# Conditioning rows on TensorE: 24 slabs as moving operand in four column quadrants instead of VectorE dot products

## The chip, the cores and the metric

The kernel runs on all 8 cores of one Trainium2 chip. Each core computes 256 of the 2048 tokens, and no core talks to another. The metric is the device time in microseconds of the slowest core; lower is better.

## The reference

One decoder layer is computed in float32. What matters here is the conditioning: `c` has 1024 numbers, `ada_w` is 1024 x 6144, and its six outputs shift, scale and gate the two halves of the layer.

```python
c_act = jax.nn.silu(c)
mod = c_act @ ada_w[l] + ada_b[l]
sh1, sc1, gt1, sh2, sc2, gt2 = jnp.split(mod, N_MOD, axis=-1)
h = modulate(rms_norm(x, norm1_g[l]), sh1, sc1)
proj = h @ w_in[l]                      # q, k, v, gates, conv inputs
...                                     # gated linear attention; GLU and a 31-tap conv
x = x + gt1[:, None, :] * y
h = modulate(rms_norm(x, norm2_g[l]), sh2, sc2)
...                                     # up-projection, 3-tap conv, SwiGLU
x = x + gt2[:, None, :] * ((jax.nn.silu(z_gate) * z_val) @ w_down[l])
```

`sh1` and `sc1` are needed from the start. `gt1`, `sh2` and `sc2`, which are columns 2048 to 5119 of `ada_w`, are needed only after the attention. `gt2` is needed at the very end.

## The kernel before

The program is written by hand, engine by engine, with semaphores; each engine does its instructions in the order in which they are written.

**Prefix.** A core needs the attention state that the tokens before its own have left. It computes it from 1792 earlier tokens in `NPRE` = 14 blocks of 128. The 14 passes of this loop fill the time from about 20 to 165 us. In pass n TensorE does, in this order: `prefix_ka(n)`, 24 matmuls in three split products (rows `wk_hi`, `wk_lo`); `prefix_decay(n-1)`, two float32 matmuls of 256 columns (L519, L521) into the left half of PSUM bank 7; `prefix_state(n-2)`, 24 matmuls (rows `km_hi`, `km_lo`), with a transpose (L574) in their middle; and a float32 matmul with 17 rows (L584, "z" below). ScalarE copies, squares and exponentiates; VectorE makes the low parts of the split slabs (`w_lo`, L1073), the keys (L1139, L1119, L1127) and the log decay `la` (L1168), on which the next L521 waits.

**The ring.** Every weight or token slab is 128 x 1024 float32 (512 KB) and goes through one ring of `NR` = 8 buffers `raw`. `STREAM` lists the slabs. SyncE issues the loads in that order, and before entry e it waits until entry e-8 has been used. In the prefix the list repeats: a token slab twice (`xt` transposed, `x` plain), then two slabs of `ada`.

**Conditioning rows.** Slabs 16 to 39 of `ada` are `gt1`, `sh2`, `sc2`. `mod_tile(m)` on VectorE multiplies such a slab by `c_row` and sums along the row (L1087), which gives 128 of the 3072 numbers. Passes 2 to 13 do two of them each: one between the keys (L1119) and the next `w_lo`, one after `la` (L1168). After the loop `mod_sums(16, 24)` adds `ada_b` in one instruction (L1093), and three more make `scale2` and two masked copies.

**After the prefix.** TensorE projects `ug0`, `uv0` and `a0` (24 matmuls each) with two blocks of `prefix_state` between them, then computes the decay of the core's own tokens (`zt`, L592) and `k1` (L597), then projects `ug1`, `uv1` and so on. VectorE splits `uv0` and `a0` (L1073), multiplies `uv0` by its gate (`glu(0)`, L1185), does 16 of the 121 tap steps of the convolution (`taps(16)`, L1202 and L1204), splits `ug1`, `uv1`, `ug2`, does 10 more taps, and goes on in this way until the attention's scores at about 265 us.

Of the kernel before, what the change touches and what calls it, by code (L numbers as in the profile page):

```python
# [68 lines left out]

C_ID, C_TRI, C_CEN, C_MASK, C_SCAN, NCONST = 0, P, 2 * P, 3 * P, 4 * P, 4 * P + OUTW  # L70

# [14 lines left out]
STREAM = [("ada", KD), SLABS[0]] + [("ada", m) for k in range(1, KD) for m in (KD + k, k - 1)] + [SLABS[1], ("ada", KD - 1)]  # L86
_ada = list(range(16, 40))
for _s in range(2, len(SLABS)):
    STREAM.append(SLABS[_s])
    if _s % 2 and 5 <= _s < NPS:  # L90
        STREAM += [("ada", m) for m in _ada[:2]]
        _ada = _ada[2:]
    if SLABS[_s][0] == "down" and 1 <= SLABS[_s][1] <= 8:
        STREAM.append(("ada", 39 + SLABS[_s][1]))
# [44 lines left out]
for _n in (SLABS[NPS:NPS + 3] + [("zt", 0), ("zt", 1), ("k1", 0)] + SLABS[NPS + 3:SLAB["v", 0]]  # L139
# [15 lines left out]
    "kv_done o_done o_sq o_scaled oss_ready o_ln o_rstd o_gated o_hi o_lo gate_in gate_ready "  # L155
    "cent_done cent_sq cent_out var_done gn_ln gn_rstd gn_done gn_silu pin_hi pin_lo pw_out p_hi p_lo "
    "y_added sq2 sq2_sum ms2_done ln2 rstd2 x2 h2 x2_pool edge h2_hi h2_lo scale2_ready "
# [4 lines left out]
def build(nc, a):  # L162
    with ExitStack() as ctx:
        def sb(name, shape, dt=F32):
            return ctx.enter_context(nc.sbuf_tensor(name, shape, dt))
# [145 lines left out]
        def _(sp):  # L311
# [6 lines left out]
            for e, name in enumerate(STREAM):  # L318
                if e == 1:
                    load(wk.rearrange("p k n -> p (k n)"), a["wk"], "wk_in")  # L320
                if e >= NR:
                    old = STREAM[e - NR]
                    if old[0] == "ada":
                        sp.wait_ge(*mod_at(old[1]))
                    else:
                        sp.wait_ge(*lo_done(SLAB[old]))
                    if old[0] == "v":
                        sp.wait_ge(sem["s0_done"], old[1] + 1)
                kind, i = name
                n = WIDTH.get(kind, 1024)  # L330
                src = {"ada": "ada", "xt": "xt", "x": "xp", "pw": "pw", "out": "wout", "gate": "wup", "val": "wup",
                       "down": "wdown", "a": "wa"}.get(kind, "win")
                row = {"q": i, "k": 2 + i, "v": 4 + i, "g": 8 + i, "uv": 12 + i, "ug": 16 + i, "val": HT + i}.get(kind, i)
                sp.dma_start(raw[e % NR][:, 0:n], a[src][row]).then_inc(raw_in[e % NR], 16)
                if e == 9:
                    load(vec[:, VEC["later"]:], a["vec"][:, VEC["later"]:], "vec_in")
                    load(alpha[:, :], a["alpha"], "alpha_in")
                if e == ENTRY["x", 2]:
                    load(const[:, C_CEN:], a["const"][:, C_CEN:], "const_in")
                    load(resid.rearrange("p k t -> p (k t)"), a["xw"], "xw_in")  # L340
# [109 lines left out]
        def _(pe):  # L450
# [72 lines left out]
            def prefix_state(n, first, last):  # L523
# [15 lines left out]
            for n in range(NPRE + 2):  # L539
# [38 lines left out]
                if n < NPRE:  # L578
# [3 lines left out]
                    else:  # L582
                        pe.wait_ge(sem["alpha_in"], 16)
                    mm(ps[6][:, 0:256], a_t[:, :], alpha[:, :], start=True, stop=True).then_inc(sem["z_done"], 1)  # L584


            pe.wait_ge(sem["alr"], 1)
            pe.wait_ge(sem["e_done"], NPRE)
            for half in range(2):
# [473 lines left out]
        def _(dve):  # L1063
# [38 lines left out]
            for k in range(KD):  # L1102
# [7 lines left out]
                splits(1)  # L1110
            left = [m for m in ADA if 16 <= m < 40]

# [17 lines left out]
            dve.wait_ge(sem["vec_in"], 32)  # L1130
            for n in range(NPRE + 1):
                if n < NPRE:
                    b = n % 2
# [29 lines left out]
                if n < NPRE:  # L1163
# [306 lines left out]
def constants():  # L1470
# [54 lines left out]
```

## Time and profile before

| what | value |
|---|---|
| three timed runs | 546.17, 547.52, 549.33 us |
| median | 547.52 us |
| profiled execution, slowest core (core 6) | span 554.5 us |
| spans of the eight cores | 540.4 to 554.5 us |
| TensorE, VectorE, ScalarE, GpSimd busy | 87%, 78%, 46%, 33% of the span |
| bytes moved by DMA | 95.25 MB, mean 172 GB/s |

The profiled execution is one execution with the profiler on; its time is its span of 554.5 us, some 7 us above the median of the timed runs. Its stages are read from it, and differences found there are added to the median. A record of a matmul lasts longer than its place in the queue, since matmuls overlap: what one costs is the distance from its start to the next one's start. A float32 matmul leaves two records.

### The profile page before, as it was taken

The numbers are of one execution on the slowest core, as the hardware profiler recorded it, in microseconds if no ns is written. First come the engines' busy times: TensorE is split into PE (matmuls) and PEld (weight loads), VectorE is DVE, ScalarE is ACT, GpSimd is POOL, SyncE is SP. The second block draws the span as 40 slices with busy tenths as digits, with TensorE's granted clock in tenths as the row PEclk, the third lists the DMA queues.
The fourth block names the chain that finished last, engine by engine and source line by source line (L and its number), as shares of the span: only waits on it lengthen the run. The fifth ranks groups of instructions, "written<-read, shape, count | busy, mean of one in ns | idle before, by whom it ended". The sixth has DMA issues, their size and how long they took to land.

```text
span 554.5 us, 9066 instructions; the slowest of 8 cores (540.4 to 554.5 us)
## 1 busy us (share of the span) xinstructions
PE 483.3 (87%) x3478; PEld 457.7 (83%) x3478; DVE 430.6 (78%) x703; ACT 257.5 (46%) x479; POOL 184.5 (33%) x120
## 2 busy tenths in 40 slices
PE   1886989989977959789797958999999999999993
PEld 1875878879967959689786948899999999999993
DVE  1644788978966898999668576999999996868754
ACT  5236867778632717044285434333333443334234
POOL 1000582223810013200013461636364654544402
PEclk9997999998988969798799997999999988888886
DMA  8999587877862334022252541456665775454002
GB/s 225 329 341 330 161 214 251 254 276 228 298 229 77 115 113 122 31 54 100 76 190 77 155 149 39 152 196 240 214 241 180 262 228 186 139 175 147 2 0 77
DMA packets 27420, 95.25 MB, mean 172 GB/s; under 512 B 3297, under 2 KB 4594, under 8 KB 27122
## 3 DMA queue, kind: packets, MB, share of 16 engines
q1 hardware_dynamic: 27378, 94.68, 52.0%
q8 instruction: 28, 0.46, 0.3%
q14 instruction: 14, 0.11, 0.1%
HBM read 93.62 MB, written 1.05 MB: 171 GB/s over the span
## 4 chain that ended last, share of the span: by engine, by line
PE 35%; DVE 29%; ACT 5%; issue 2%; DVEq 0%; ACTq 0%
PE ps L454 11%; DVE w_lo L1073 11%; PE ps L456 11%; PE ps L455 11%; DVE arena L1204 5%; DVE arena L1087 3%; DVE arena L1430 2%; ACT w_hi L796 1%; DVE h_lo L1325 1%; DVE arena L1434 1%; ACT arena L1050 1%; DVE km_hi L1323 1%; PE ps L731 1%; DVE hx L1222 1%; DVE km_lo L1325 1%
## 5 line engine op out<-in xcount | busy, mean ns | idle before, releaser
L454 PE MATMUL ps<-h_hi,w_hi 128*128 128x258 f32 (+1 forms) x584 | 179.2, 307 | 32.6 <-DVE w_lo L1073 17.3
L1073 DVE TENSOR_TENSOR w_lo<-raw,w_hi 128x1024 fp32r<-128x1024 f32 (+1 forms) x100 | 163.4, 1660 | 19.5 <-ACT w_hi L796 17.5
L455 PE MATMUL ps<-h_lo,w_hi 128*128 128x258 f32 (+1 forms) x584 | 175.7, 301 | 0.0
L456 PE MATMUL ps<-h_hi,w_lo 128*128 128x258 f32 (+1 forms) x584 | 175.5, 300 | 0.0
L454 PEld LDWEIGHTS ps<-h_hi,w_hi 128*128 128x128 f32 x584 | 121.6, 208 | 37.7 <-issue 19.2
L366 POOL TENSOR_TENSOR w_lo<-raw,w_hi 128x1024 fp32r<-128x1024 f32 x27 | 69.9, 2590 | 180.5 <-ACT w_hi L796 180.5
L455 PEld LDWEIGHTS ps<-h_lo,w_hi 128*128 128x128 f32 x584 | 122.0, 209 | 0.0
L456 PEld LDWEIGHTS ps<-h_hi,w_lo 128*128 128x128 f32 x584 | 121.9, 209 | 0.0
L796 ACT ACTIVATE w_hi<-raw 128x1024 fp32r<-128x1024 f32 (+1 forms) x104 | 104.1, 1031 | 6.8 <-DMA raw<-in_xt 6.7
L454 PE MATMUL ps<-km_hi,w_hi 128*128 128x256 f32 x288 | 87.1, 302 | 1.4 <-DVE w_lo L1073 1.3
L455 PE MATMUL ps<-km_lo,w_hi 128*128 128x256 f32 x288 | 83.3, 289 | 0.0
L456 PE MATMUL ps<-km_hi,w_lo 128*128 128x256 f32 x288 | 83.2, 289 | 0.0
L1087 DVE SCALAR_TENSOR_TENSOR arena<-raw,c_row 128x1024 f32<-128x1024 f32 x40 | 55.9, 1398 | 9.0 <-ACT c_row L808 6.3
L454 PEld LDWEIGHTS ps<-km_hi,w_hi 128*128 128x128 f32 x288 | 57.4, 199 | 3.0 <-DVE w_lo L1073 1.9
L455 PEld LDWEIGHTS ps<-km_lo,w_hi 128*128 128x128 f32 x288 | 57.5, 200 | 0.3
L1430 DVE SCALAR_TENSOR_TENSOR arena<-ps,vec,arena 128x256 f32<-128x256 f32 x88 | 37.3, 474 | 26.0 <-ACT arena L1047 26.0
L456 PEld LDWEIGHTS ps<-km_hi,w_lo 128*128 128x128 f32 x288 | 57.4, 199 | 0.0
L1047 ACT ACTIVATE arena<-ps,vec 128x256 f32<-128x256 f32 x44 | 24.6, 561 | 66.6 <-PE ps L456 66.6
L1204 DVE SCALAR_TENSOR_TENSOR arena<-arena,vec 128x258 f32<-128x258 f32 x116 | 52.7, 499 | 1.6
L361 POOL TENSOR_SCALAR w_hi<-raw 128x1024 fp32r<-128x1024 f32 x23 | 43.0, 1869 | 11.4 <-DMA raw<-in_xt 11.4
L454 PE MATMUL ps<-wk_hi,w_hi 128*128 128x272 f32 x112 | 37.2, 332 | 8.3 <-DVE w_lo L1073 8.3
L376 POOL TENSOR_TENSOR arena<-arena 128x256 f32<-128x256 f32 x13 | 14.6, 1126 | 73.8 <-PE ps L521 73.8
(185 smaller groups left out, 659.9 us busy)
## 6 DMA issues: line engine op xcount, KB each, us to landing
raw<-in_ada SPq DMA_DIRECT2D x48, 512.0 KB, 5.8
raw<-in_wup SPq DMA_DIRECT2D x44, 512.0 KB, 4.5
raw<-in_wdown SPq DMA_DIRECT2D x22, 512.0 KB, 4.7
raw<-in_win SPq DMA_DIRECT2D x20, 512.0 KB, 4.2
raw<-in_xt SPq DMA_DIRECT2D x14, 512.0 KB, 6.8
raw<-in_xp SPq DMA_DIRECT2D x14, 512.0 KB, 8.0
raw<-in_wout SPq DMA_DIRECT2D x8, 512.0 KB, 4.8
resid<-in_xw SPq DMA_DIRECT2D x1, 1152.0 KB, 13.3
```

What stands on the lines that cost most here:

```text
L361: nc.gpsimd.tensor_scalar(hi, r, 1.0, 0.0, ALU.mult, ALU.add).then_inc(sem["hi_pool"], 1)
L366: nc.gpsimd.tensor_tensor(lo, r, hi.bitcast(F32), ALU.subtract).then_inc(sem["lo_pool"], 1)
L376: nc.gpsimd.tensor_tensor(la_sum[:, :], la_sum[:, :], la[n % 2][:, :], ALU.add).then_inc(sem["la_sum"], 1)
L454: mm(dst, wh, xh, start=start, stop=False)
L455: mm(dst, wh, xl, start=False, stop=False)
L456: return mm(dst, wl, xh, start=False, stop=stop)
L796: A(w_hi[SLOT[s]][:, 0:n], raw_of(SLABS[s])[:, 0:n], ACT.Copy).then_inc(sem["hi_act"], 1)
L1047: A(cbuf[ht % 2][i], rot((name, ht), OUTW)[:, 2:OUTW], ACT.Identity, scale=v("ffn_w", 2 * 2 * HT + n), bias=v("ffn_b", n)).then_inc(sem["c ...
L1073: V.tensor_tensor(w_lo[SLOT[s]][:, 0:n], raw_of(SLABS[s])[:, 0:n], w_hi[SLOT[s]][:, 0:n].bitcast(F32), ALU.subtract).then_inc(sem["lo_dve" ...
L1087: V.scalar_tensor_tensor(junk[:, :], raw_of(("ada", m))[:, :], 1.0, c_row[:, :], ALU.mult, ALU.mult, accum_out=acc[:, m:m + 1]).then_inc(s ...
L1204: ins = V.scalar_tensor_tensor(conv[:, i, :], src, w, conv[:, i, :], ALU.mult, ALU.add)
L1430: V.scalar_tensor_tensor(dst, x, v("ffn_w", tap * 2 * HT + n), dst, ALU.mult, ALU.add)\
```

## The change

The 24 slabs are stored in another layout (`mid`: the contraction runs over partitions, 1024 output columns per slab) and TensorE uses them as the moving operand. `middle_rows(m)` does four float32 matmuls for a slab: the same 32 columns of `c_b` as weights (so that 32 output rows are all the same), 256 of the slab's columns each, and each into its own 32 partitions of the right half of bank 7. Two slabs accumulate there; VectorE adds the sum of each pair into `mid` in SBUF (`middle_added`). At the end `middle_turned` brings the rows into columns with six small matmuls against `C_SEL`, and three additions put the bias on. A ring buffer with a `mid` slab is free when TensorE has read it.

```diff
     if _s % 2 and 5 <= _s < NPS:
-        STREAM += [("ada", m) for m in _ada[:2]]
+        STREAM += [("mid", m) for m in _mid[:2]]
...
+                    elif old[0] == "mid":
+                        sp.wait_ge(sem["mid_done"], old[1] + 1)
...
             def prefix_decay(n):
                 dst = ps[7][:, 0:256]
+                if 2 <= n < NPRE:
+                    pe.wait_ge(sem["mid_added"], n - 1)
...
+            def middle_rows(m):
+                pe.wait_ge(*arrived(("mid", m)))
+                if m % 2 == 0:
+                    pe.wait_ge(sem["e_done"], m // 2 + 2)
+                for g in range(4):
+                    last = mm(ps[7][32 * g:32 * g + 32, 256:512], c_b[:, m % KD, 0:32], raw_of(("mid", m))[:, 256 * g:256 * g + 256],
+                              start=(m % 2 == 0), stop=(m % 2 == 1))
+                last.then_inc(sem["mid_done"], 1)
+            def middle_turned():
+                pe.wait_ge(sem["mid_added"], 12)
+                pe.wait_ge(sem["e_done"], NPRE)
+                pe.wait_ge(sem["const_in"], 32)
+                for q in range(3):
+                    for j in range(2):
+                        last = mm(ps[7][:, 480 + 8 * q + 4 * j:480 + 8 * q + 4 * j + 4], mid[:, q, j * P:(j + 1) * P],
+                                  const[:, C_SEL:C_SEL + 4], start=True, stop=True)
+                last.then_inc(sem["mid_turned"], 1)
...
+                if 2 <= n < NPRE:
+                    middle_rows(2 * (n - 2))
+                    middle_rows(2 * (n - 2) + 1)
+                elif n == NPRE + 1:
+                    middle_turned()
             pe.wait_ge(sem["alr"], 1)
-            pe.wait_ge(sem["e_done"], NPRE)
+            pe.wait_ge(sem["mod_sum"], KD + 1)
...
+            def middle_added(j):
+                q = j // 4
+                dve.wait_ge(sem["mid_done"], 2 * j + 2)
+                if j % 4:
+                    dve.wait_ge(sem["mid_added"], j)
+                    V.tensor_tensor(mid[:, q, :], mid[:, q, :], ps[7][:, 256:512], ALU.add).then_inc(sem["mid_added"], 1)
+                else:
+                    V.tensor_copy(mid[:, q, :], ps[7][:, 256:512]).then_inc(sem["mid_added"], 1)
...
             for n in range(NPRE + 1):
+                if n >= 3:
+                    middle_added(n - 3)
...
-                if n >= 2 and left:
-                    mod_tile(left.pop(0))
...
-            mod_sums(16, 24)
+            splits(SLAB["a", 0] + 1)
+            dve.wait_ge(sem["mid_turned"], 1)
+            for q in range(3):
+                b = v("ada_b", 16 + 8 * q, 8).rearrange("p (g j) -> p j g", j=2)
+                ins = V.tensor_tensor(mod[:, 16 + 8 * q:24 + 8 * q].rearrange("p (g j) -> p j g", j=2),
+                                      ps[7][:, 480 + 8 * q:488 + 8 * q].rearrange("p (j g) -> p j g", g=4), b, ALU.add)
+            ins.then_inc(sem["mod_sum"], 1)
...
-            splits(SLAB["a", 0] + 1)
```

How instructions move is shown at three places. The first is VectorE in one pass of the prefix loop, before, from the log decay of one pass to that of the next:

```order
L1168 SCALAR_TENSOR_TENSOR arena<-ps,arena 128x256 [waits la_sum,z_ln]
L1087 SCALAR_TENSOR_TENSOR arena,acc<-raw,c_row 128x1024 [waits mod_acc,raw_in3]
L1139 SCALAR_TENSOR_TENSOR arena<-ps,stat,arena 128x272 [waits rstd_pre,a_done]
L1073 TENSOR_TENSOR w_lo<-raw,w_hi 128x1024 [waits hi_act,kk_done]
L1119 SCALAR_TENSOR_TENSOR arena<-arena,vec 128x256 [waits acck,e_done]
L1087 SCALAR_TENSOR_TENSOR arena,acc<-raw,c_row 128x1024 [waits mod_acc,raw_in6]
L1073 TENSOR_TENSOR w_lo<-raw,w_hi 128x1024 [waits hi_act]
L1127 SCALAR_TENSOR_TENSOR km_lo<-arena,stat,km_hi 128x256 [waits km_hi]
L1168 SCALAR_TENSOR_TENSOR arena<-ps,arena 128x256 [waits la_sum,z_ln]
```

The same stretch of VectorE after the change (line numbers are those of the changed kernel; L1208 is the log decay, L1181, L1104, L1159 and L1167 are L1139, L1073, L1119 and L1127 of before):

```order
L1208 SCALAR_TENSOR_TENSOR arena<-ps,arena 128x256 [waits la_sum,z_ln]
L1149 TENSOR_TENSOR mid<-mid,ps 128x256 [waits mid_added,mid_done]
L1181 SCALAR_TENSOR_TENSOR arena<-ps,stat,arena 128x272 [waits rstd_pre,a_done]
L1104 TENSOR_TENSOR w_lo<-raw,w_hi 128x1024 [waits hi_act,kk_done]
L1159 SCALAR_TENSOR_TENSOR arena<-arena,vec 128x256 [waits acck,e_done]
L1104 TENSOR_TENSOR w_lo<-raw,w_hi 128x1024 [waits hi_act]
L1167 SCALAR_TENSOR_TENSOR km_lo<-arena,stat,km_hi 128x256 [waits km_hi]
```

Both dot products of the pass are gone, and an addition of 256 columns stands where the second was. The second place is TensorE at the end of a pass, after the change (L610 is z, L457 to L459 begin the next `prefix_ka`; before, L454 followed L584 directly):

```order
L459 MATMUL ps<-km_hi,w_lo 128x256
L610 MATMUL ps<-alpha,a_t 128x256 [waits la_done,at_ready]
L545 MATMUL ps<-raw,arena 32x256 [waits e_done,raw_in2]
L545 MATMUL ps<-raw,arena 32x256 x3
L545 MATMUL ps<-raw,arena 32x256 [waits raw_in3]
L545 MATMUL ps<-raw,arena 32x256 x3
L457 MATMUL ps<-wk_hi,w_hi 128x272 [waits kk_done,lo_dve]
```

Eight matmuls were added between z and the next pass. The third place is VectorE just behind the loop, before:

```order
L1173 CAST mask<-const 128x128 x3
L1093 TENSOR_TENSOR mod<-acc,vec 128x24 [waits mod_acc]
L1098 SCALAR_TENSOR_TENSOR scale<-mod,vec 128x8 [waits mod_sum]
L1178 TENSOR_SCALAR scale_in<-scale,vec 128x8 [waits scale2_ready]
L1179 TENSOR_SCALAR shift_in<-mod,vec 128x8
L1073 TENSOR_TENSOR w_lo<-raw,w_hi 128x1024 [waits hi_act] x2
L1185 TENSOR_TENSOR arena<-ps,arena 128x288 [waits sg_ready,slab_done]
```

And the same place after the change (L1104 splits `uv0` and `a0`, L1230 is `glu(0)`), with the piece of TensorE that it waits for below it (L459 is the last of `prefix_state(13)`, L623 is `zt`):

```order
L1211 CAST mask<-const 128x128 x3
L1104 TENSOR_TENSOR w_lo<-raw,w_hi 128x1024 [waits hi_act] x2
L1217 TENSOR_TENSOR mod<-ps,vec 128x2x4 [waits mid_turned]
L1217 TENSOR_TENSOR mod<-ps,vec 128x2x4 x2
L1129 SCALAR_TENSOR_TENSOR scale<-mod,vec 128x8 [waits mod_sum]
L1223 TENSOR_SCALAR scale_in<-scale,vec 128x8 [waits scale2_ready]
L1224 TENSOR_SCALAR shift_in<-mod,vec 128x8
L1230 TENSOR_TENSOR arena<-ps,arena 128x288 [waits sg_ready,slab_done]
```

```order
L459 MATMUL ps<-km_hi,w_lo 128x256
L556 MATMUL ps<-const,mid 128x4 [waits const_in,e_done,mid_added]
L556 MATMUL ps<-const,mid 128x4 x5
L623 MATMUL ps<-arena,alpha 128x258 [waits mod_sum,alr]
```

The two splits now stand ahead of the bias additions, and everything of VectorE from `glu(0)` on stands behind a wait for `mid_turned`, which TensorE gives after `prefix_state(13)`.

## Rows read from the trace of the kernel before

**Rows 1.** The page: span and the chain that ended last, by engine.

```profile
span 554.5 us, 9066 instructions; the slowest of 8 cores (540.4 to 554.5 us)
PE 35%; DVE 29%; ACT 5%; issue 2%; DVEq 0%; ACTq 0%
```

**Rows 2.** TensorE of core 6 in order of time, one pass (start, length, engine, line).

```profile
98.33 0.69 PE L584 MATMUL ps<-alpha,a_t 17*128 17x256 f32 x2
98.96 0.39 PE L454 MATMUL ps<-wk_hi,w_hi 128*128 128x272 f32 x1
...
102.09 0.59 PE L519 MATMUL ps<-arena,ones 128*128 128x256 f32 x2
102.52 0.59 PE L521 MATMUL ps<-arena,const 128*128 128x256 f32 x2
...
106.01 0.69 PE L584 MATMUL ps<-alpha,a_t 17*128 17x256 f32 x2
```

**Rows 3.** TensorE of core 6: z of passes 2 and 13, and `ug0`.

```profile
63.88 0.69 PE L584 MATMUL ps<-alpha,a_t 17*128 17x256 f32 x2 [0.15 <-ACT a_t L864]
...
156.81 0.69 PE L584 MATMUL ps<-alpha,a_t 17*128 17x256 f32 x2
159.94 0.58 PE L454 MATMUL ps<-h_hi,w_hi 128*128 128x288 f32 x1 [2.43 <-DVE h_lo L1160]
```

**Rows 4.** The same two z of core 2.

```profile
64.14 0.69 PE L584 MATMUL ps<-alpha,a_t 17*128 17x256 f32 x2
...
152.36 0.69 PE L584 MATMUL ps<-alpha,a_t 17*128 17x256 f32 x2
```

**Rows 5.** The same two z of core 4.

```profile
63.89 0.81 PE L584 MATMUL ps<-alpha,a_t 17*128 17x256 f32 x2
...
160.11 0.81 PE L584 MATMUL ps<-alpha,a_t 17*128 17x256 f32 x2
```

**Rows 6.** Core 4, 65-155 us: busy PE, PEld, DVE, ACT, POOL; clock, DMA share, GB/s.

```profile
65.00:155.00 90.00, 90.00 (x572) 82.53 (x571) 77.69 (x110) 64.45 (x137) 45.57 (x36) 0.81 0.69 239
```

**Rows 7.** ScalarE's waits, core 6, 64 to 157 us: total, times, longest.

```profile
ACT w_hi L796 <- DMA raw<-in_xt: 6.7, 6, 1.8
ACT arena L825 <- DMA raw<-in_xp: 3.7, 7, 1.4
```

**Rows 8.** L1087 in the prefix: ns min/median/max; and what follows one of them.

```profile
L1087 DVE SCALAR_TENSOR_TENSOR arena<-raw,c_row x24: 1207/1214/1487, 64.1 to 160.5; 128x1024 f32<-128x1024 f32 x24
...
83.29 1.29 DVE L1073 TENSOR_TENSOR w_lo<-raw,w_hi 128x1024 fp32r<-128x1024 f32 x1 [0.38 <-ACT w_hi L796]
```

**Rows 9.** TensorE's small float32 matmuls later, core 6.

```profile
264.82 2.05 PE L666 MATMUL ps<-arena 64*2 64x2 f32 x24
...
276.01 1.67 PE L690 MATMUL ps<-arena 2*64 2x128 f32 x32
```

**Rows 10.** The chain that ended last, one piece: L631, eight full matmuls of 128 columns.

```profile
254.72 2.17 PE ps L631 x16
```

**Rows 11.** VectorE of core 6 behind the loop.

```profile
168.20 0.17 DVE L1093 TENSOR_TENSOR mod<-acc,vec 128x24 f32<-128x24 f32 x1
...
168.87 2.35 DVE L1073 TENSOR_TENSOR w_lo<-raw,w_hi 128x1024 fp32r<-128x1024 f32 x2
175.15 0.46 DVE L1185 TENSOR_TENSOR arena<-ps,arena 128x288 f32<-128x288 f32 x1 [3.92 <-PE ps L456]
...
183.84 1.22 DVE L1073 TENSOR_TENSOR w_lo<-raw,w_hi 128x1024 fp32r<-128x1024 f32 x1
187.22 2.36 DVE L1073 TENSOR_TENSOR w_lo<-raw,w_hi 128x1024 fp32r<-128x1024 f32 x2 [2.17 <-ACT w_hi L796]
```

**Rows 12.** TensorE of core 6 behind the loop: `zt`.

```profile
183.66 1.13 PE L592 MATMUL ps<-arena,alpha 16*128 16x258 f32 x4
```

**Rows 13.** Core 6, 190 to 250 us: columns as in Rows 6.

```profile
190.00:250.00 60.00, 47.74 (x337) 46.32 (x335) 57.57 (x119) 23.15 (x37) 11.45 (x12) 0.86 0.29 92
```

**Rows 14.** Cores: span from the first to the last instruction, mean granted clock.

```profile
core 4: 547.5 us, clock 0.883
```

More of the change, by code:

```diff
@@ L68 @@
 NVEC = _at
-C_ID, C_TRI, C_CEN, C_MASK, C_SCAN, NCONST = 0, P, 2 * P, 3 * P, 4 * P, 4 * P + OUTW
+C_ID, C_TRI, C_CEN, C_MASK, C_SCAN, C_SEL, NCONST = 0, P, 2 * P, 3 * P, 4 * P, 4 * P + OUTW, 4 * P + OUTW + 4
 SLABS = []
@@ L86 @@
 STREAM = [("ada", KD), SLABS[0]] + [("ada", m) for k in range(1, KD) for m in (KD + k, k - 1)] + [SLABS[1], ("ada", KD - 1)]
-_ada = list(range(16, 40))
+_mid = list(range(24))
 for _s in range(2, len(SLABS)):
@@ L90 @@
     if _s % 2 and 5 <= _s < NPS:
-        STREAM += [("ada", m) for m in _ada[:2]]
-        _ada = _ada[2:]
+        STREAM += [("mid", m) for m in _mid[:2]]
+        _mid = _mid[2:]
     if SLABS[_s][0] == "down" and 1 <= SLABS[_s][1] <= 8:
@@ L155 @@
     "kv_done o_done o_sq o_scaled oss_ready o_ln o_rstd o_gated o_hi o_lo gate_in gate_ready "
-    "cent_done cent_sq cent_out var_done gn_ln gn_rstd gn_done gn_silu pin_hi pin_lo pw_out p_hi p_lo "
+    "mid_done mid_added mid_turned cent_done cent_sq cent_out var_done gn_ln gn_rstd gn_done gn_silu pin_hi pin_lo pw_out p_hi p_lo "
     "y_added sq2 sq2_sum ms2_done ln2 rstd2 x2 h2 x2_pool edge h2_hi h2_lo scale2_ready "
@@ L195, in build @@
         stat = sb("stat", [P, 3 * NPRE])
+        mid = sb("mid", [P, 3, 256])
         rstd_b = sb("rstd_b", [P, W])
@@ L330, in _ @@
                 n = WIDTH.get(kind, 1024)
-                src = {"ada": "ada", "xt": "xt", "x": "xp", "pw": "pw", "out": "wout", "gate": "wup", "val": "wup",
+                src = {"ada": "ada", "mid": "mid", "xt": "xt", "x": "xp", "pw": "pw", "out": "wout", "gate": "wup", "val": "wup",
                        "down": "wdown", "a": "wa"}.get(kind, "win")
-                row = {"q": i, "k": 2 + i, "v": 4 + i, "g": 8 + i, "uv": 12 + i, "ug": 16 + i, "val": HT + i}.get(kind, i)
+                row = {"q": i, "k": 2 + i, "v": 4 + i, "g": 8 + i, "uv": 12 + i, "ug": 16 + i, "val": HT + i, "ada": i if i < 16 else i - 24}.get(kind, i)
                 sp.dma_start(raw[e % NR][:, 0:n], a[src][row]).then_inc(raw_in[e % NR], 16)
@@ L1110, in _ @@
                 splits(1)
-            left = [m for m in ADA if 16 <= m < 40]
+            def middle_added(j):
[6 more added lines that the diff above has]
+                    V.tensor_copy(mid[:, q, :], ps[7][:, 256:512]).then_inc(sem["mid_added"], 1)
             def keys(n):
@@ L1168, in _ @@
                     V.scalar_tensor_tensor(la[b][:, :], ps[6][:, 0:256], 0.0, zt[:, :], ALU.min, ALU.subtract).then_inc(sem["la_done"], 1)
-                if n >= 2 and left:
-                    mod_tile(left.pop(0))
             dve.wait_ge(sem["const_in"], 32)
@@ L1477, in constants @@
     eye = np.eye(P)
-    return np.concatenate([eye, later, eye - 1.0 / P, causal, scan], 1).astype(np.float32)
+    first = i[:, None] == 32 * np.arange(4)[None, :]
+    return np.concatenate([eye, later, eye - 1.0 / P, causal, scan, first], 1).astype(np.float32)
 def kernel(**inputs):
@@ L1491 @@
         "alpha": np.concatenate([x["w_alpha"][0], x["b_alpha"]], 0),
-        "ada": np.concatenate([slabs(x["ada_w"][0][:, :D]), x["ada_w"][0][:, D:].T.reshape(-1, P, D)], 0),
+        "ada": np.concatenate([slabs(x["ada_w"][0][:, :D])]
+                              + [x["ada_w"][0][:, c:c + D].T.reshape(-1, P, D) for c in (D, 5 * D)], 0),
+        "mid": x["ada_w"][0][:, 2 * D:5 * D].reshape(KD, P, 3, D).transpose(2, 0, 1, 3).reshape(3 * KD, P, D),
         "win": slabs(np.concatenate([w_in[:, :COL_A], w_in[:, COL_UV:]], 1)),
```

## The prediction

> **What bounds the kernel now.** I read four views, in this order. The page's chain of what ended last names TensorE for 35% and VectorE for 29% of the span [rows 1]: both carry the end, in different stages, so a busy share alone decides nothing. The stage that changes is the prefix loop, so I went to the order in time of TensorE there. One undisturbed pass lasts from z at 98.33 to z at 106.01, 7.68 us, and TensorE has no hole in it [rows 2]. The loop on core 6 takes from z of pass 2 at 63.88 to z of pass 13 at 156.81, 92.93 us for 11 passes [rows 3]; 11 undisturbed passes would be 84.5. So 8.4 us of that stretch are waits and a spell of lower clock, and all the rest is TensorE's own queue. Other cores say the same more strongly: core 2 takes 88.22 us [rows 4], and core 4 takes 96.22 [rows 5] with TensorE busy for 90.00 of 90 us at a granted clock of 0.81 [rows 6], which is nothing but queue. The third view is the list of waits. Where passes of core 6 are longer, ScalarE had waited for token slabs: 6.7 us for `xt` and 3.7 us for `x` [rows 7]. SyncE issues those behind the `ada` slabs of two passes on, whose buffers VectorE's second dot product frees, so VectorE enters the loop through the ring. The fourth view is VectorE behind the loop. There it idles 3.92 us for `uv0`, then does `glu(0)`, 16 taps and the split of `ug1` from 175.15 to 185.06, and waits 2.17 us more for ScalarE before the split at 187.22 [rows 11]. From 190 to 250 us it is busy 57.57 of 60 us, TensorE 47.74 [rows 13]: there VectorE is the bound, and what makes it late at 187 is late at the end.
>
> **What goes away.** 24 dot products of 1.214 us [rows 8], 29 us of VectorE. In each pass the first stands in a hole: the next `w_lo` at 83.29 still waited for ScalarE [rows 8], and the chain keys, `km_hi`, `w_hi` that it waits for stays as it is. The second stands ahead of the next pass's key rows (L1139), which need 24 matmuls of TensorE first. Taking both away shortens no undisturbed pass, since TensorE had no hole. What it can give back is waits: by the prices below the buffers of a pair come free 1.1 and 1.6 us after z starts, while VectorE came to its second dot product only after `la`, and the token slabs are issued right behind. I count all waits for data as gone and even the spell of lower clock: core 6's 8.4 us is the most that can be had. In exchange VectorE gets an addition of 256 columns per pass, at most the 0.46 us of L1185, which reads 288 columns of PSUM [rows 11]. I cost it at nothing, since it stands where VectorE waits for TensorE's next 24 matmuls, 3.13 us [rows 2]. If that cover were gone, `prefix_decay` would begin up to 0.46 us late, 5 us over the loop.
>
> **What TensorE gets in the loop.** Eight float32 matmuls of 256 columns per pass. One costs 0.43 us at full clock: L519 at 102.09, L521 at 102.52 [rows 2]. If the four quadrants ran one after another, a slab would cost 1.72 and a pass 3.44 us. If all four run side by side, 0.43 and 0.86. The trace has float32 matmuls in parts of the array: L690 makes 16 of them (32 records) with 128 columns in halves of the array, 1.67 us [rows 9]. At 0.215 each, half of L519's price, they would be 3.4 us: two ran at a time, and the halves are independent. For quadrants I take the same, four at a time. A change of shape costs too: z with 17 rows lasts 0.63 us to the next start where its columns are worth 0.43 [rows 2], 0.2 for two changes; one more change per pass is 0.1, and weights for eight matmuls with nothing to hide the first load, 0.04. So a pass costs 1.0 us more, between 0.86 and 3.44; the nearest row is L690, so the value is near the lower end.
>
> The Trainium skill ("TensorE: Matmul & The Clock Gate", the table under "Why this matters for your kernels") gives 2.38 times the speed for three 32-column tiles of 512 columns, not 3. Scaled to four tiles that is an estimate of 1.1 us per pair instead of 0.86, or 1.25 with the shape change, and the sum below would be 2.7 us more. Row L690 shows the full factor for two tiles, so the trace agrees only as far as two.
>
> Pass by pass: 7.68 + 1.0 = 8.68, 11 passes 95.5, and 0.3 for the two matmuls that pass 5 has in addition. Core 6: 95.8 against 92.93, +2.9. Core 2: +7.6. Core 4, where a pair costs 1.0/0.81 = 1.23: +13.5. The pair of pass 13 is free: `ug0` waits 2.43 us for `h_lo` behind it [rows 3]. The metric is the slowest core, which was one like core 6; I take **+5.5** for the loop, between core 6 and core 2 with the slow-clocked cores in mind.
>
> **What moves behind the loop.** This is the larger term. The split of `uv0` now stands ahead of the additions: they lasted from 168.20 to 168.87 [rows 11], so TensorE's stretch from `uv0` to `prefix_state(13)` comes 0.67 us earlier and ends at 183.66 - 0.67 = 183.0 [rows 12]. Then TensorE turns the rows: six matmuls, twelve weight loads. L631's full-width float32 matmuls take 2.17 us for 16 records, 0.136 per record [rows 10]; twelve of them 1.6, and less because only 4 columns stream; the lower bound is L666's mixed small ones, 2.05 us for 24 records, 0.085 [rows 9], or 1.0. I take 1.5, plus 0.2 until VectorE sees the result: 184.7. VectorE, which had nothing to do since 171, now does six small instructions where four took 0.67 us: 1.1. `glu(0)` starts at 185.8 instead of 175.15. Queued behind it are 16 taps and the split of `ug1`, 9.91 us, so the split of `uv1` starts at 195.7 instead of 187.22: **+8.5**. TensorE itself now waits for `mod_sum` before `zt` (+1.4) and then for the split of `ug1`, 10 us late; ScalarE's 2.17 us wait is swallowed, and is already in the 8.5. Nothing later gives it back, since VectorE is busy to 250 us and the chain of what ended last goes on from there without a hole. A cold restart of TensorE after 9 us of idleness may add 1 to 3 us to `ug1`; VectorE has 10 taps and 16 more instructions to do meanwhile, so I count it at nothing.
>
> **Sum.** 5.5 + 8.5 = 14.0 us on the median of 547.52: **561.5 us**, 2.6% slower.
>
> **The rivals.**
>
> *Quadrants in series.* If only halves of the array run side by side, or float32's two records of a quadrant block the next quadrant, a pass costs 1.8 to 3.5 us more. In series it is 11 x 2.5 = 27.5 us above the forecast, 589 us. For it: no row shows four at a time. Against it: L690's two at a time, which also leave two records each. Chance 0.11.
>
> *The slow-clocked core decides.* Cores at 0.81 in the loop had no waits to give back: +13.5 + 8.5 = 22, so 547.5 + 22 = 569.5 us. For it: core 4's row [rows 6]. Against it: its clock over the whole span is 0.883 [rows 14], so it made up elsewhere for the loop, and it ended 7 us before core 6. Chance 0.10.
>
> *The stall is hidden.* VectorE's taps could be early enough that 10 us of delay are taken up by later holes. Then only the loop counts: 553 us. Against it: 57.57 of 60 us busy [rows 13]. Chance 0.09.
>
> *Faster: the ring was the pace.* If the waits for token slabs spread to every pass (each pass then is worth 7.68 once VectorE no longer holds the buffers) and the pairs slip into TensorE's seams, the loop loses 8.4 us, and if the turn costs its 1.5 us only, the kernel takes 540.6 us. It decides only where 11 pairs and the stall together cost less than 8.4 us, that is with pairs at 0.6 us and a stall under 2 us. Chance 0.06. That nothing moves (the rest of the chance, 0.04) needs a stall near zero with pairs at 0.8.
>
> **How the numbers follow.** The forecast with its own spread (pairs at 0.9 to 1.3 us, stall 7.5 to 10, loop by core 3 to 8) has 0.60, from 556 to 568 us. With the slow-clocked core above and the hidden stall below it I hold 0.79 in the range 551 to 576. Half a percent (2.7 us) is about what a measurement of this kernel can tell from no change. Faster by more than that 0.07, same 0.05, slower 0.88.
>
> **What would show it.** In the profile after: passes of 8.7 us from z to z on a core with full clock, hardly any waits of ScalarE for `xt` and `x`, eight quadrant matmuls in 1.0 us. VectorE idle from 171 plus the loop's shift for some 14 us until TensorE's turn, `glu(0)` right after it, the first tap about 10.6 us later behind `uv0` than before, and the distance from there to the scores unchanged. It is wrong if the quadrant matmuls start 0.2 us or more apart (series), or if VectorE shows holes of 8 us in all between 190 and 265 us.

## The result, and the profile after

| | median | runs |
|---|---|---|
| before | 547.52 us | 546.17 to 549.33, 3 runs |
| after | 559.49 us | 558.82 to 559.70, 3 runs |

The kernel is slower. The medians of all runs are 12.0 us apart (2.2%), where the sum had said 14.0. Some executions of each of these kernels have a lower clock on the cores of one die and take longer, and the ratios to before in this document leave those out: here the ratio is 1.019, with a 95% interval of 1.014 to 1.0239. The profiled execution of after has its slowest core at 557.6 us; that is the core in all rows of after below.

First the page of after: span, busy time, and the chain that ended last, by engine.

```profile
span 557.6 us, 9438 instructions; the slowest of 8 cores (550.7 to 557.6 us)
...
PE 485.9 (87%) x3682; PEld 455.7 (82%) x3682; DVE 408.7 (73%) x669; ACT 258.3 (46%) x479; POOL 172.1 (31%) x120
...
PE 62%; DVE 26%; ACT 5%; issue 4%; DMA 2%; POOL 0%; DVEq 0%; ACTq 0%; POOLq 0%
```

VectorE's share of busy time fell from 78% to 73%, and the kernel got slower: what left VectorE was hardly what the end waited for.

TensorE in one pass of the loop, in order of time (start, length, engine, line; L610 is z, L545 the quadrant matmuls). This answers to [rows 2].

```profile
67.26 0.69 PE L610 MATMUL ps<-alpha,a_t 17*128 17x256 f32 x2
67.89 1.07 PE L545 MATMUL ps<-raw,arena 128*32 128x256 f32 x16
68.89 0.39 PE L457 MATMUL ps<-wk_hi,w_hi 128*128 128x272 f32 x1
...
72.02 0.59 PE L524 MATMUL ps<-arena,ones 128*128 128x256 f32 x2
72.45 0.59 PE L526 MATMUL ps<-arena,const 128*128 128x256 f32 x2
...
75.94 0.69 PE L610 MATMUL ps<-alpha,a_t 17*128 17x256 f32 x2
```

The pair of slabs takes 68.89 - 67.89 = 1.00 us, and the pass 75.94 - 67.26 = 8.68, where an unhindered pass took 7.68 before. All eight cores repeat 8.7 in every later pass but the one that ends at z of pass 5 (9.2, it has two more matmuls), and TensorE has hardly a hole (it is busy for 89.85 us or more of the 90 from 65 to 155 us, on every core). Where the profile before had 0.81 as the granted clock of cores 4 and 5 [rows 6], this one has 1.00 on each core (65 to 155 us, columns as in [rows 6]; core 4):

```profile
65.00:155.00 90.00, 89.90 (x737) 77.11 (x738) 55.65 (x77) 66.44 (x139) 35.45 (x36) 1.00 0.68 234
```

ScalarE's waits, 64 to 175 us, answer to [rows 7]:

```profile
ACT arena L888 <- PE ps L526: 15.2, 10, 4.1
ACT a_t L895 <- PE ps L600: 11.6, 11, 1.1
...
ACT arena L856 <- DMA raw<-in_xp: 0.2, 1, 0.2
```

The 10.4 us of waits for token slabs are down to 0.2. TensorE sets the pace now.

Behind the loop, TensorE (answers to [rows 3] and [rows 12]; L556 turns the rows, L623 is `zt`):

```profile
163.22 0.69 PE L610 MATMUL ps<-alpha,a_t 17*128 17x256 f32 x2
163.85 1.07 PE L545 MATMUL ps<-raw,arena 128*32 128x256 f32 x16
166.35 0.37 PE L457 MATMUL ps<-h_hi,w_hi 128*128 128x288 f32 x1 [1.43 <-DVE h_lo L1200]
...
170.04 0.59 PE L526 MATMUL ps<-arena,const 128*128 128x256 f32 x2
174.47 0.37 PE L457 MATMUL ps<-h_hi,w_hi 128*128 128x288 f32 x1 [3.84 <-DVE w_lo L1104]
...
187.88 1.40 PE L556 MATMUL ps<-const,mid 128*128 128x4 f32 x12
189.78 1.10 PE L623 MATMUL ps<-arena,alpha 16*128 16x258 f32 x4 [0.50 <-DVE mod L1217]
...
200.08 0.61 PE L457 MATMUL ps<-h_hi,w_hi 128*128 128x288 f32 x1 [8.57 <-DVE w_lo L1104]
```

And VectorE there (answers to [rows 11]; L1217 adds the bias, L1230 is `glu(0)`, L1249 the taps, L1104 the splits):

```profile
173.12 2.35 DVE L1104 TENSOR_TENSOR w_lo<-raw,w_hi 128x1024 fp32r<-128x1024 f32 x2
189.32 0.31 DVE L1217 TENSOR_TENSOR mod<-ps,vec 128x8 f32<-128x8 f32 x3 [13.85 <-PE ps L556]
...
190.14 0.45 DVE L1230 TENSOR_TENSOR arena<-ps,arena 128x288 f32<-128x288 f32 x1
190.63 0.41 DVE L1247 TENSOR_SCALAR arena<-arena,vec 128x258 f32<-128x258 f32 x1
191.07 7.82 DVE L1249 SCALAR_TENSOR_TENSOR arena<-arena,vec 128x258 f32<-128x258 f32 x15
198.81 3.49 DVE L1104 TENSOR_TENSOR w_lo<-raw,w_hi 128x1024 fp32r<-128x1024 f32 x3
```

VectorE stands still for 13.85 us, until TensorE has turned the rows behind `prefix_state(13)`. `glu(0)` starts 190.14 - 174.47 = 15.67 us behind `uv0`; before it was 4.91 (175.15 against 170.24, where `uv0` of core 6 began). The bank that `glu(0)` reads was full long before. The stall then comes back to TensorE as 8.57 us ahead of `ug1`.

Where the 12 us went is seen in distances, as means over cores. "Before" are the six cores that ran the loop at full clock (0.98 to 1.00), "after" all eight. "The scores" is the end of the last record of L666 (L697 after).

| stretch | before | after | difference |
|---|---|---|---|
| start to z of pass 2 | 63.8 | 65.1 | +1.3 |
| z of pass 2 to z of pass 13 | 90.4 (88.2 to 92.9) | 96.0 (96.0 to 96.1) | +5.6 |
| z of pass 13 to the last decay (L521, L526) | 8.2 | 6.8 | -1.4 |
| last decay to `glu(1)` | 34.8 (34.6 to 35.5) | 42.6 (42.5 to 43.4) | +7.8 |
| `glu(1)` to the scores | 66.8 | 65.7 | -1.1 |
| the scores to the end | 282.1 (278.3 to 287.6) | 277.3 (275.4 to 278.4) | -4.8 |

Up to the scores the sum is +12.2, to the end +7.4. The last row is not the change's: nothing of it stands behind the scores, and four cores of before, the longest among them, had spells of lower clock there, cores 0 and 1 between 280 and 420 us (0.85 and 0.86) and cores 6 and 7 between 420 and 540 (0.85). Core 6 of before and core 0 of after (columns as in [rows 6]):

```profile
420.00:540.00 120.00, 119.44 (x907) 118.54 (x907) 94.85 (x123) 43.99 (x65) 53.78 (x23) 0.85 0.43 147
...
420.00:540.00 120.00, 119.38 (x981) 118.32 (x981) 104.65 (x133) 47.30 (x70) 58.56 (x25) 1.00 0.50 167
```

The profiled execution of before was a long one: the mean of its eight spans is 546.7 us, where the 33 later executions of the same kernel have 539.8 to 544.3 and the three of after 553.6 to 554.5. So the 12.2 us up to the scores are what belongs beside the 12.0 of the medians, though no trace of an ordinary execution of before shows its last stretch.

Cores 4 and 5 took 96.2 us before in the second stretch, at a clock of 0.81, and 96.1 after, at 1.00.

### The profile page after: what moved, and what is told of

The parts are those of the page before. It is cut to its first block, busy times and chain, and to the rows that moved or that the text cites. A ratio compares the mean times of both kernels' runs of the same rounds, so it can differ in the third digit from the quotient of the medians.

```text
span 557.6 us, 9438 instructions; the slowest of 8 cores (550.7 to 557.6 us)
## 1 busy us (share of the span) xinstructions
PE 485.9 (87%) x3682; PEld 455.7 (82%) x3682; DVE 408.7 (73%) x669; ACT 258.3 (46%) x479; POOL 172.1 (31%) x120
## 4 chain that ended last, share of the span: by engine, by line
PE 62%; DVE 26%; ACT 5%; issue 4%; DMA 2%; POOL 0%; DVEq 0%; ACTq 0%; POOLq 0%
PE ps L457 18%; PE ps L459 16%; PE ps L458 16%; DVE w_lo L1104 9%; DVE arena L1249 6%; PE ps L489 2%; DMA raw<-in_ada 2%; PE ps L545 2%; DVE arena L1118 2%; DVE arena L1475 2%; PE ps L610 1%; ACT w_hi L827 1%; PE ps L524 1%; PE ps L526 1%; DVE h_lo L1370 1%
## 5 line engine op out<-in xcount | busy, mean ns | idle before, releaser
L457 PE MATMUL ps<-h_hi,w_hi 128*128 128x258 f32 (+1 forms) x584 | 175.3, 300 | 36.7 <-DVE w_lo L1104 22.5
L1104 DVE TENSOR_TENSOR w_lo<-raw,w_hi 128x1024 fp32r<-128x1024 f32 (+1 forms) x100 | 163.1, 1658 | 28.0 <-ACT w_hi L827 25.5
L458 PE MATMUL ps<-h_lo,w_hi 128*128 128x258 f32 (+1 forms) x584 | 172.2, 295 | 0.0
L459 PE MATMUL ps<-h_hi,w_lo 128*128 128x258 f32 (+1 forms) x584 | 172.1, 295 | 0.0
L457 PEld LDWEIGHTS ps<-h_hi,w_hi 128*128 128x128 f32 x584 | 116.6, 200 | 42.1 <-DVE w_lo L1104 21.0
L459 PEld LDWEIGHTS ps<-h_hi,w_lo 128*128 128x128 f32 x584 | 117.2, 201 | 0.0
L458 PEld LDWEIGHTS ps<-h_lo,w_hi 128*128 128x128 f32 x584 | 117.1, 201 | 0.0
L457 PE MATMUL ps<-km_hi,w_hi 128*128 128x256 f32 x288 | 85.2, 296 | 1.7 <-DVE w_lo L1104 1.3
L459 PE MATMUL ps<-km_hi,w_lo 128*128 128x256 f32 x288 | 81.3, 282 | 0.0
L457 PEld LDWEIGHTS ps<-km_hi,w_hi 128*128 128x128 f32 x288 | 54.6, 190 | 3.3 <-DVE w_lo L1104 1.9
L458 PEld LDWEIGHTS ps<-km_lo,w_hi 128*128 128x128 f32 x288 | 54.7, 190 | 0.3
L459 PEld LDWEIGHTS ps<-km_hi,w_lo 128*128 128x128 f32 x288 | 54.7, 190 | 0.0
L1249 DVE SCALAR_TENSOR_TENSOR arena<-arena,vec 128x258 f32<-128x258 f32 x116 | 52.7, 499 | 1.6
L379 POOL TENSOR_TENSOR arena<-arena 128x256 f32<-128x256 f32 x13 | 17.7, 1361 | 101.0 <-PE ps L526 101.0
L457 PE MATMUL ps<-wk_hi,w_hi 128*128 128x272 f32 x112 | 37.7, 336 | 9.2 <-DVE w_lo L1104 9.2
L1081 ACT ACTIVATE arena<-arena 128x256 f32<-128x256 f32 x22 | 9.2, 418 | 57.7 <-DVE arena L1475 57.7
```

The costliest lines, as they stand in the source:

```text
L379: nc.gpsimd.tensor_tensor(la_sum[:, :], la_sum[:, :], la[n % 2][:, :], ALU.add).then_inc(sem["la_sum"], 1)
L457: mm(dst, wh, xh, start=start, stop=False)
L458: mm(dst, wh, xl, start=False, stop=False)
L459: return mm(dst, wl, xh, start=False, stop=stop)
L1104: V.tensor_tensor(w_lo[SLOT[s]][:, 0:n], raw_of(SLABS[s])[:, 0:n], w_hi[SLOT[s]][:, 0:n].bitcast(F32), ALU.subtract).then_inc(sem["lo_dve" ...
L1249: ins = V.scalar_tensor_tensor(conv[:, i, :], src, w, conv[:, i, :], ALU.mult, ALU.add)
```

## The experiments

The expectations were written before each kernel ran. The runs of the kernel before on the same chips had a median of 548.15 us (14 runs, beside the first four kernels) and 547.77 us (19 runs, beside the last two).

**The turn early.** If the stall is a matter of queue order alone, the turn can stand right behind `uv0`, which is all that `glu(0)` needs; the sums are complete by then.

```diff
                     project(("uv", 0), whole)
+                    middle_turned()
...
-                elif n == NPRE + 1:
-                    middle_turned()
```

> The changed kernel (559.5 us) with one move: the turn of the rows stands on TensorE right after the projection of uv0, ahead of 48 state matmuls and the projection of a0, instead of behind them. Nothing is left out. Theory (VectorE's wait for the turn is the larger term): VectorE waits some 2 us behind uv0 instead of 13.9, glu(0) and the 16 taps are covered again by TensorE's stretch, and only the turn's 1.4 us stay on the path: 552.5 us, 551 to 554.5. Rival (the end is set by the loop's longer passes and VectorE catches up later anyway): 558 us or more.

Measured: 550.89 us (9 runs), ratio to before 1.0063 (1.0036 to 1.009). VectorE and TensorE behind the loop:

```profile
177.16 1.40 PE L556 MATMUL ps<-const,mid 128*128 128x4 f32 x12
187.20 1.13 PE L622 MATMUL ps<-arena,alpha 16*128 16x258 f32 x4
...
189.37 0.40 PE L457 MATMUL ps<-h_hi,w_hi 128*128 128x288 f32 x1 [0.40 <-DVE w_lo L1103]
```

```profile
178.59 0.31 DVE L1216 TENSOR_TENSOR mod<-ps,vec 128x8 f32<-128x8 f32 x3 [5.23 <-PE ps L556]
...
179.42 0.45 DVE L1229 TENSOR_TENSOR arena<-ps,arena 128x288 f32<-128x288 f32 x1
```

The same six matmuls, and the same 1.40 us, but VectorE's hole is 5.23 instead of 13.85 us and TensorE's 0.40 instead of 8.57. The loop still takes 96.0 us. From the last decay to `glu(1)` it is 35.5 us on all eight cores, 7.2 less than in after, and the medians are 559.49 - 550.89 = 8.6 us apart (9.2 if each is taken against the before of its own measurement). So the place of the turn in TensorE's queue cost 7 to 9 us. The time is just below the range that was expected (551 to 554.5). It is only 2.7 us above before, where the loop and this stretch alone are 5.6 and 0.6 longer; the mean of the eight spans is 547.2 us against 541.8 (medians over the executions), 5.4 more, so it is the slowest core that lies closer to the others here, and why is open.

**The rows thin.** Each quadrant matmul streams 8 columns instead of 256; nearly all of the rows are left uncomputed. Slabs, waits, additions and the late turn stay.

```diff
-  mm(ps[7][32 * g:32 * g + 32, 256:512], c_b[:, m % KD, 0:32], raw_of(("mid", m))[:, 256 * g:256 * g + 256],
+  mm(ps[7][32 * g:32 * g + 32, 256:264], c_b[:, m % KD, 0:32], raw_of(("mid", m))[:, 256 * g:256 * g + 8],
```

> The changed kernel with 8 columns instead of 256 in each quadrant matmul, so that most of the rows are left uncomputed and the conditioning is wrong; number of instructions, waits, loads and the turn stay. Theory (the loop is TensorE's queue, and each pair costs it 1.0 us of which 0.86 is streaming): passes of 7.85 to 7.95 us instead of 8.67, 11 of them 8 to 9 us less, no waits for token slabs: 551 us. Rival (with TensorE faster the waits for data of before come back, since they belong to the ring): passes stay uneven with a mean over 8.2, 555 us or more.

Measured: 552.56 us (4 runs), ratio to before 1.009 (1.0059 to 1.012). One pass of TensorE:

```profile
89.68 0.69 PE L610 MATMUL ps<-alpha,a_t 17*128 17x256 f32 x2
90.30 0.31 PE L545 MATMUL ps<-raw,arena 128*32 128x8 f32 x16
...
97.58 0.69 PE L610 MATMUL ps<-alpha,a_t 17*128 17x256 f32 x2
```

A pass takes 7.90 us, eleven take 88.5 to 89.4. The columns themselves are worth 6.9 us of the whole kernel (559.49 - 552.56) and 7.0 of the loop. That is less than the 8 to 9 us expected: a plain pass is 0.77 us shorter, 8.5 for eleven, but 1.5 us came back. More than half of it is in the last of the eleven, 8.74 us on cores 0 and 5, where L524 waits 0.56 us for VectorE's addition of the pair (L1149). The waits for token slabs, on which the rival rested, stay small (ScalarE's are 2.0 us or less on each core). Against a pass of 7.67 without any quadrant matmul (below), the part that doesn't depend on columns is 0.23 us a pass, for sixteen weight loads and the changes of shape together.

**One quadrant.** All four matmuls of a slab write the same 32 partitions and do not accumulate; three quarters of each sum are overwritten. The columns and weights are the same, but nothing can run side by side.

```diff
-  mm(ps[7][32 * g:32 * g + 32, 256:512], c_b[:, m % KD, 0:32], ...
-     start=(m % 2 == 0), stop=(m % 2 == 1))
+  mm(ps[7][0:32, 256:512], c_b[:, m % KD, 0:32], ...
+     start=True, stop=True)
```

> The changed kernel with all four matmuls of a slab written to the first 32 partitions, each by itself, so that they cannot run side by side; three quarters of the rows are lost and pairs aren't accumulated. Theory (four quadrants ran at once, and that alone keeps a pair at 1.0 us): eight matmuls of 0.43 us in a row, 3.5 us per pair, passes of 11.2 us, 559.5 + 28.5 = 588 us. Rival (the time of a pair is something else than side-by-side streaming, such as the pace of issue): passes near 8.7 us, under 562 us.

Measured: 591.35 us in the profiled execution, whose trace this is, and 605.47 us in the other, in which cores 6 and 7 had a mean clock of 0.89 and 0.90. TensorE of core 5:

```profile
98.71 0.69 PE L610 MATMUL ps<-alpha,a_t 17*128 17x256 f32 x2
99.34 3.64 PE L545 MATMUL ps<-raw,arena 128*32 128x256 f32 x16
102.91 0.40 PE L457 MATMUL ps<-wk_hi,w_hi 128*128 128x272 f32 x1
```

A pair takes 102.91 - 99.34 = 3.57 us against 1.00, on every core eleven passes take 124.1 us against 96.0, and the profiled execution is 32 us longer than after's median. The quadrants of after do run side by side, and this is what keeps the change from being the rival of 589 us.

**The dot products together** (an edit of the kernel before). Both dot products of a pass stand ahead of `w_lo`, so that the ring's buffers come free earlier. My theory was that the waits for token slabs [rows 7] are the loop's pace; the rival was that the delay of `la` is.

```diff
                 if n >= 2 and left:
                     mod_tile(left.pop(0))
+                    mod_tile(left.pop(0))
                 splits(2 * n + 4, ...
...
-                if n >= 2 and left:
-                    mod_tile(left.pop(0))
```

> The kernel before (547.5 us) with one move: the second dot product of each pass stands right behind the first, ahead of the split of the plain token slab. Nothing is left out. Theory (the uneven passes of before came from token slabs issued late behind the buffer that the second dot product frees): ScalarE's 10.4 us of waits for xt and x shrink to under 3 us, the 11 passes take 85 to 89 us instead of 88 to 93, and the kernel 542 to 546 us. Rival (the waits are the cost of bandwidth, or the split that now comes 1.2 us later takes the place of them): 547 us or more, with VectorE's own lateness in the list of waits.

Measured: 550.98 us (6 runs), ratio to before 1.0062 (1.0039 to 1.0085): slower, and my theory fell. The waits of 64 to 160 us, core 1:

```profile
PE ps L521 <- DVE arena L1169: 5.1, 5, 1.9
...
ACT w_hi L796 <- DMA raw<-in_xt: 1.2, 2, 0.8
...
ACT arena L825 <- DMA raw<-in_xp: 0.9, 2, 0.7
```

ScalarE's waits for DMA fell, as I wanted: from 10.4 us on core 6 of before to 2.1 here, and over the cores at full clock from 5.5 to 11.4 us to 0.4 to 3.4. But TensorE's decay matmul L521 now waits 4.2 to 6.0 us for `la` (L1169 in this kernel), where it waited 1.0 to 2.2, and eleven passes still take 90.7 to 92.7 us. With the next experiment this says that what slowed the loop before was two dot products of 1.214 us per pass [rows 8] in VectorE's queue, at either place: in one they hold ring buffers, in the other `la`.

**The dot products thin** (an edit of the kernel before). The 24 multiply 8 columns instead of 1024; the numbers are left uncomputed. This is what taking them off VectorE gives while their slabs still go through the ring.

```diff
-  V.scalar_tensor_tensor(junk[:, :], raw_of(("ada", m))[:, :], 1.0, c_row[:, :], ...
+  n = 8 if 16 <= m < 40 else D
+  V.scalar_tensor_tensor(junk[:, 0:n], raw_of(("ada", m))[:, 0:n], 1.0, c_row[:, 0:n], ...
```

> The kernel before with the 24 dot products of the prefix cut to 8 of their 1024 columns, so that these conditioning numbers are wrong; their places, waits and loads stay. It takes 24 x 1.15 = 27 us of work from VectorE and gives TensorE nothing. Theory (the loop is TensorE's queue and the dot products lie in holes of VectorE; only the early passes wait, for token slabs): the 11 passes take 86 to 89 us instead of 88 to 93, and the kernel gains 2 to 5 us, 543 to 546. Rival (VectorE's relief is worth its size on the path): 535 us or less.

Measured: 545.35 us (10 runs), ratio to before 0.9952 (0.9929 to 0.9975). Eleven passes take 85.2 to 87.8 us, and a plain pass has no hole:

```profile
104.58 0.69 PE L584 MATMUL ps<-alpha,a_t 17*128 17x256 f32 x2
...
112.25 0.69 PE L584 MATMUL ps<-alpha,a_t 17*128 17x256 f32 x2
```

So relief of VectorE is worth 2.4 us at the end, some 4 in the loop (a mean of 86.2 us against 90.4). Eleven pairs at 1.00 cannot be paid from it.

**The rows shared** (an edit of the kernel before). A version built from these results. The sixteen slabs of `gt1` and `sh2` stay on VectorE, but with one dot product per pass (ahead of `w_lo`) and four behind the loop. The eight slabs of `sc2` go to TensorE in quadrants, into the right half of bank 3, at two places where TensorE waits for VectorE anyway: five ahead of `v0`, three ahead of `v3`. The turn stands behind the attention's outputs. Nothing is left out.

```diff
-        STREAM += [("ada", m) for m in _ada[:2]]
-        _ada = _ada[2:]
+        STREAM.append(("ada", _ada.pop(0)))
+    if NPS <= _s < NPS + 3:
+        STREAM += [("ada", _ada.pop(0)) for _ in range(1 + (_s == NPS + 2))]
+    if SLABS[_s] == ("v", 0):
+        STREAM += [("mid", m) for m in range(5)]
+    if SLABS[_s] == ("v", 2):
+        STREAM += [("mid", m) for m in range(5, 8)]
...
             for i in range(4):
+                for m in {0: range(5), 3: range(5, 8)}.get(i, ()):
+                    middle_rows(m)
                 project(("v", i), mixed)
```

> Nothing is left out. VectorE keeps 16 of the 24 slabs as dot products (gt1 and sh2), one per pass in the hole ahead of the split and four behind the last pass, where it waits anyway. TensorE does the 8 slabs of sc2 in quadrants, but where it is idle: 5 ahead of v0 and 3 ahead of v3, in one accumulation group; the turn stands behind the attention's outputs. Theory (only what stands on TensorE's full queue or ahead of VectorE's full queue costs): passes of 7.7 us with a few early waits, no stall at glu(0), 8 quadrant slabs of 0.5 us hidden in holes of 3 to 4 us: 543.5 us, 541 to 546, faster than both. Rival (the rows cost wherever they stand, and the ring is worse off with 12 more slabs in the middle of the kernel): 548 us or more.

Measured: 543.62 us (7 runs), ratio to before 0.9923 (0.9896 to 0.9949), so 0.8% faster than before, and faster than after. TensorE of core 5, the slowest (L550 the quadrants):

```profile
72.69 0.69 PE L614 MATMUL ps<-alpha,a_t 17*128 17x256 f32 x2
...
80.36 0.69 PE L614 MATMUL ps<-alpha,a_t 17*128 17x256 f32 x2
...
221.93 0.79 PE L633 MATMUL ps<-arena,const 128*128 128x258 f32 x2 [0.67 <-DVE arena L1306]
222.64 2.38 PE L550 MATMUL ps<-raw,c_keep 128*32 128x256 f32 x40
224.96 0.39 PE L463 MATMUL ps<-h_hi,w_hi 128*128 128x258 f32 x1
...
242.50 1.50 PE L550 MATMUL ps<-raw,c_keep 128*32 128x256 f32 x24
245.15 0.39 PE L463 MATMUL ps<-h_hi,w_hi 128*128 128x258 f32 x1 [1.15 <-DVE w_lo L1109]
```

A pass takes 7.67 us with a dot product in it, and eleven take 85.7 to 86.1. The five slabs take 2.32 us, and `v0` starts 3.03 us behind L633 (224.96 - 221.93); before, on the same core number, it started 2.94 us behind (L603, then a hole of 2.15 us). The three ahead of `v3` end before a hole of 1.15 us, and from `v0` to `v3` it is 245.15 - 224.96 = 20.19 us, where it was 20.28 before (255.69 - 235.41, core 5). The quadrant matmuls are free here. The gain over before is about that of the loop (4.4 us); which part of it is owed to the eight slabs on TensorE, and which to the places of the other sixteen and to the lighter ring, was not run apart.

## Why the prediction came out as it did, point by point

**Quadrants run side by side.** Right, and the value of 1.0 us for a pair was the measured 1.00. The Trainium skill ("TensorE: Matmul & The Clock Gate", the table under "Why this matters for your kernels") had led to an estimate of 1.1 us, or 1.25 with the change of shape. The trace does not agree with an estimate scaled that way: 1.00 us with the change of shape in it, 3.6 times less than in one quadrant. What was argued from two halves [rows 9] held for four quadrants, and for the two records of a float32 matmul. The row was further off than the prediction said: 24 of L690's 32 records have 64 rows as well as 64 columns of weights, and 8 have 2 rows, so none of them fills half of the array by columns alone. The rival in series was shut out by the experiment that made it come true: 591 us where 589 had been worked out.

**The loop, +5.5 us.** On the six cores that ran at full clock before, eleven passes went from a mean of 90.4 to 96.0 us: +5.6. The sum of it as the experiments have it is +9.8 for the pairs (from the mean of 86.2 us with thin dot products) and -4.2 for VectorE's relief. On the two cores that it worked out, +2.9 and +7.6 us were forecast and +3.1 and +7.8 came, taken against the mean of after. The pass with two more matmuls costs 0.5 us more, where 0.3 was taken. On cores 4 and 5 the step failed: it had them at +13.5, and they lost nothing (96.2 to 96.1), because their clock of 0.81 in the loop was 1.00 in the execution after. The low clock is thus not a property of these cores. That rival (569.5 us) took the clock of one execution for a property of the kernel. Since I chose the loop's value "with the slow-clocked cores in mind", it is some luck that the value fits the others.

**The pair of pass 13 is free.** Right: `ug0` starts 3.13 us behind z in both traces (159.94 - 156.81 before, 166.35 - 163.22 after), and its wait went from 2.43 to 1.43 us. The prediction had no term for what follows: before, `ug0` opened with a record of 0.58 us [rows 3], after with one of 0.37, and from there to the last decay it took 5.17 us (to 165.11 in the trace of before) against 3.69 now. On core 6 the granted clock from 160 to 165 us was 0.68; in the same stretch after (166 to 171) it was 1.00. Over the cores this gives back about 1.4 us. It is tempting to say that the pair did it by making the hole shorter, but the traces do not bear that out. Core 7 of before and core 0 of the shared rows, neither with a pair there:

```profile
155.52 0.37 PE L454 MATMUL ps<-h_hi,w_hi 128*128 128x288 f32 x1 [2.43 <-DVE h_lo L1160]
...
154.24 0.37 PE L463 MATMUL ps<-h_hi,w_hi 128*128 128x288 f32 x1 [2.43 <-DVE h_lo L1200]
```

Behind the same hole of 2.43 us these kept their clock and took 3.69 us, as did seven of eight cores with the rows shared and four of eight with thin dot products. Why five of the six cores of before did not stays open.

**Waits for token slabs go.** Right in the trace (10.4 to 0.2 us). The mechanism that the fast rival built on them was wrong, as the dot products together showed: with those waits nearly gone the loop was no shorter.

**The turn and the stall, +8.5 us.** Right in place, and 0.7 us too large. The turn took 1.40 us (1.5 predicted), VectorE went on 0.04 us behind it (0.2 predicted), and the small operations took 190.14 - 189.32 = 0.82 (1.1 predicted). The 8.5 was a difference of times with the loop left as it was, so the last decay is where to measure from. From there the split of `uv1` began 187.22 - 165.11 = 22.11 us later before. Now it is the second of the three splits from 198.81, 3.49 / 3 = 1.16 us each, so it starts at 199.97, or 29.93 behind 170.04: +7.8, the same as the row for `glu(1)`. (Measured from `uv0` it is +8.5, but `uv0` itself comes 0.7 us earlier behind the last decay, 4.43 against 5.13 us, as the prediction had it.) Moving the turn gained 7 to 9 us. This was the term that decided; the rival that hides the stall (553 us) is out.

**Nothing gives it back.** Nearly. Between 190 and 265 us VectorE is busy for 72.1 of 75 us, so it has no holes to take the delay up; still 1.1 of the 7.8 us came back before the scores. The terms close so: 14.0 for the sum, +0.1 for the loop, -0.7 for the stall, -1.4 behind `ug0`, -1.1 before the scores, and +1.3 for the start of pass 2, which the sum did not have, make the 12.2 of the distances. That the forecast came within 2.0 us of the median is owed in part to misses of both signs. The cold start of TensorE at `ug1` was counted at nothing; it cost TensorE 1.4 us (below), and the loss up to `glu(1)` is no larger than the stall alone.

If the two edits of after could be added up, which no run shows, they would give 559.49 - 8.6 (turn) - 6.9 (columns of the rows) = 544.0 us; before with thin dot products took 545.35.

## What to carry to other kernels

Work that moves to another engine also takes its place in that engine's in-order queue: a 1.4 us job cost 7 to 9 us more where it stood than 72 matmuls earlier, because its consumer's whole queue stood behind it. In the earlier place the stretch up to `glu(1)` was only 0.6 us longer than in the kernel without it (35.5 against 34.8). Before relieving a busy engine, price the relief by making its work thin; 24 dot products of 1.21 us, 29 us of VectorE's time, were worth 2.4 us here. Measure a stretch from a point that the change does not move. Work handed to TensorE belongs where TensorE waits, not in a loop that it paces.

## What the runs showed of the hardware

Four float32 matmuls of 32 weight columns and 256 moving columns, in four column quadrants, run side by side: for two such groups sixteen records in 1.00 us with the changes of shape, against 3.57 us in one quadrant, and 0.46 us per slab of four matmuls where five slabs follow each other. With 8 columns instead of 256 they made a pass 0.23 us longer.

A hole in TensorE's work can cost more than its length. Core 0 of after, in three stretches (columns as in [rows 6]): `ug0` behind a hole of 1.43 us, `uv0` behind a hole of 3.84 us, from 0.5 us behind its start on, and the first part of `ug1` behind 8.57 us.

```profile
166.00:171.00 5.00, 4.28 (x28) 3.86 (x28) 1.35 (x4) 0.87 (x3) 0.00 (x0) 1.00 0.85 292
...
175.00:179.00 4.00, 4.00 (x21) 4.00 (x21) 0.47 (x1) 0.00 (x0) 0.00 (x0) 0.58 0.77 254
...
200.00:204.00 4.00, 3.92 (x20) 3.92 (x21) 3.89 (x7) 0.00 (x0) 0.00 (x0) 0.63 0.57 172
```

The means of 0.58 and 0.63 are mixes of the two levels, 1.2 and 2.4 GHz: from 200.73 to 202.65 us the starts are 0.24 us apart, from 203.06 on 0.13. Twelve matmuls in 203.06 - 200.08 = 2.98 us, where they take 12 x 0.133 = 1.6 at full clock, is 1.4 us lost.

What sets the clock of 0.81 that cores 4 and 5 had in one execution stays open: on all eight cores it was 1.00 in the loop of after. Within one kernel it changes too: over the whole span, core 2 of the thin rows had a mean of 0.95 in one execution and 0.90 in another.
